# Sparse attention: index products in float32r halves, a ring for the scores, and the search's bracket on GpSimd

**Profile.** One profiled execution on the slowest core, in us unless ns is written; L12 is line 12 of the kernel. 1 busy time (PEld: TensorE's weight loads), 2 busy tenths in 40 slices (PEclk: granted clock), 3 DMA queues, 4 the chain that ended last, 5 costly groups with the idle time before them and its releaser, 6 DMA issues. The chain is left out here.

```text
span 6533.6 us, 79784 instructions
## 1 busy us (share of the span) xinstructions
PE 5883.1 (90%) x25717; PEld 3491.1 (53%) x25717; DVE 3718.7 (57%) x10807; ACT 2857.3 (44%) x6063; POOL 92.3 (1%) x172
## 2 busy tenths in 40 slices
PE   5999999999899997678888999999999999987998
PEld 2444444444466765445555555566666666743444
DVE  1111111111265554888889898888888888363554
ACT  1222222222254544445555666666666665421332
POOL 0000000000000000000000000000000000000000
PEclk8999999999899999789999999999999999988999
DMA  3111111111500002111100000000000000123443
GB/s 131 43 45 55 43 45 55 43 45 50 151 30 28 33 28 83 36 42 32 34 17 7 12 7 12 7 7 12 7 7 7 7 3 5 53 101 107 153 154 115
DMA packets 215253, 301.97 MB, mean 46 GB/s; under 512 B 38115, under 2 KB 169891, under 8 KB 213731
## 3 DMA queue, kind: packets, MB, share of 16 engines
q1 hardware_dynamic: 202514, 256.85, 12.3%
q0 software_dynamic: 12368, 40.71, 1.6%
HBM read 189.98 MB, written 120.08 MB: 47 GB/s over the span
## 5 line engine op out<-in xcount | busy, mean ns | idle before, releaser
L453 PE MATMUL t_zp<-t_w,t_xT 128*128 128x512 f32 (+1 forms) x3696 | 1444.4, 551 | 42.5 <-DVE t_w L406 42.5
L1008 PE MATMUL p_SC<-p_ikT,p_iq 128*128 128x512 f32 (+3 forms) x2272 | 1103.2, 590 | 251.2 <-DVE p_mc L1152 248.8
L453 PEld LDWEIGHTS t_zp<-t_w,t_xT 128*128 128x128 f32 x3696 | 662.9, 192 | 779.2 <-issue 736.4
L1035 PEld LDWEIGHTS p_OP<-p_bv,p_PT 128*128 128x128 f32 x6336 | 870.2, 198 | 387.5 <-issue 343.3
L1084 ACT ACTIVATE p_relu<-p_SC 128x512 f32<-128x512 f32 (+3 forms) x1136 | 629.7, 564 | 612.9 <-PE p_SC L1008 513.2
L999 PE MATMUL p_SC<-p_bkT,p_bq 128*128 128x512 f32 (+3 forms) x1728 | 847.6, 573 | 20.9 <-DVE p_mc L1152 20.6
L1008 PEld LDWEIGHTS p_SC<-p_ikT,p_iq 128*128 128x128 f32 x2272 | 418.0, 196 | 817.4 <-DVE p_mc L1152 462.5
L1035 PE MATMUL p_OP<-p_bv,p_PT 128*128 128x64 f32 x6336 | 835.4, 275 | 9.8 <-ACT p_PT L1075 9.7
L288 ACT ACTIVATE t_z<-t_zp,t_rstd 128x512 f32<-128x512 f32 (+1 forms) x231 | 146.6, 635 | 1312.1 <-PE t_zp L453 1312.1
L1075 ACT ACTIVATE p_PT<-p_TP 128x512 f32<-128x512 f32 (+3 forms) x864 | 485.1, 562 | 483.0 <-PE p_TP L1025 481.7
L1220 DVE TENSOR_SCALAR_CACHE_REDUCE p_Y<-p_X,p_col 128x1024 bf16<-128x1024 f32 (+7 forms) x624 | 686.2, 1104 | 1.8 <-issue 0.3
(11 more groups left out here) (254 smaller groups left out, 5403.0 us busy)
## 6 DMA issues: line engine op xcount, KB each, us to landing
scr_qkT<-t_qT SPq DMA_DIRECT2D x33, 960.0 KB, 3.7
scr_part<-w_o POOLq DMA_DIRECT2D x96, 198.0 KB, 2.2
f_part<-scr_part SPq DMA_DIRECT2D x32, 594.0 KB, 4.7
t_x<-in_x_prompt SPq DMA_DIRECT2D x32, 512.0 KB, 3.8
f_gate<-scr_gate SPq DMA_DIRECT2D x32, 512.0 KB, 7.8
f_x<-in_x_prompt SPq DMA_DIRECT2D x32, 512.0 KB, 3.5
out_y_p<-f_y POOLq DMA_DIRECT2D x32, 512.0 KB, 6.8
p_iq<-scr_qkT SPq DMA_DIRECT2D x120, 128.0 KB, 2.8
```

The source lines that it names most:

```text
L453: mm = pe.matmul(zp[(NZ * p + c) % 2][:, 0:n], xT[:, p, k, :], w[:, k, a:a + n], start=(k == 0), stop=(k == KD - 1))
L1008: pe.matmul(bank(ring["I", t, k])[:, 0:w], iq[:, t % 2, h, :], ikT[:, 512 * c:512 * c + w], start=True, stop=True).then_inc(s_ready, 1)
L1035: mm = pe.matmul(OP[n % 2][:, 0:HD], PT[:, m % 2, b, :], bv[:, 4 * g + b, s * HD:(s + 1) * HD], start=(g == 0 and b == 0), stop=(last and ...
```

**Starting point.**

| | us |
|---|---|
| median of 3 runs | 6540.11 |
| the three runs | 6540.11, 6575.42, 6534.53 |
| span of the profiled execution | 6533.6 |
| busy in it: TensorE (PE) | 5883.1 (90%) |
| VectorE (DVE) | 3718.7 (57%) |
| ScalarE (ACT) | 2857.3 (44%) |
| GpSimd (POOL) | 92.3 (1%) |

**Reference program.**

```python
def _dsa_attend(q, qi, wi, pos_q, k, v, ki, topk):
    dots = jnp.einsum('nthd,nsd->ntsh', qi.astype(f32), ki.astype(f32)) * IDX_DIM ** -0.5
    score = jnp.einsum('ntsh,nth->nts', jax.nn.relu(dots), wi.astype(f32)) * IDX_HEADS ** -0.5
    score = jnp.where(admissible[None], score, -jnp.inf)
    _, sel = lax.top_k(score, topk)
    ...
    s = jnp.einsum('ntkgd,ntjkd->ntkgj', qg, kg) * HEAD_DIM ** -0.5
    s = jnp.where(sel_ok[:, :, None, None, :], s, -jnp.inf)
    p = jax.nn.softmax(s, axis=-1)
    return jnp.einsum('ntkgj,ntjkd->ntkgd', p, vg).reshape(N, T, B_Q)
```

**Modification.** Four things change. In the projection, the turned index queries and keys are also split into a high half (a copy rounded to float32r) and a low half (what is left); the keys' two halves are stacked on the 128 partitions, where the same 64 rows stood twice before, and all go through a scratch array of their own. Each index product becomes two float32r products into the same bank, low and high queries against the stacked keys (no factor 0.5 in the ReLU any more). The scores, which had three buffers of 4096 columns, get a ring of nine pieces of 1024. From the ninth tile on, the chain between two counts moves from VectorE to GpSimd, which works column by column: VectorE waits for it (`aimed`) ahead of each count, and GpSimd for the count (`counted`).

```diff
         qT = sb("qT", [P, 2, TW])
+        halves = sb("halves", [P, 2, XW], F32R)
...
+                sp.wait_ge(halves_out, 2 * (2 * u + p + 1))
+                sp.dma_start(scr["halves"][bass.ts(t, P), :], halves[:, p, :].bitcast(F32)).then_inc(qT_stored[p], 16)
...
+            def split(u, p, src, i, high, low, low_src):
+
+                dve.tensor_copy(high, src).then_inc(high_out, 1)
+                dve.wait_ge(high_out, 2 * (2 * u + p) + i + 1)
+                same = high if i == 0 else high[HD:P, :]
+                dve.tensor_tensor(low, low_src, same, ALU.subtract).then_inc(halves_out, 1)
+
             def qT_out(u, p, start=False):
                 for i in range(4):
                     n = 4 if i < 3 else T_N - 12
                     dve.wait_ge(z_turned, 4 * (2 * u + p) + i + 1)
                     if i == 0 and not start:
-                        dve.wait_ge(qT_stored[p], 16 * u)
-                    dve.tensor_copy(qT[:, p, i * 512:i * 512 + n * P],
-                                    tp[i % 2][:, 0:n, :].rearrange("q a b -> q (a b)")).then_inc(qT_ready, 1)
+                        dve.wait_ge(qT_stored[p], 32 * u)
+                    turned = tp[i % 2][:, 0:n, :].rearrange("q a b -> q (a b)")
+                    if i == 0:
+                        split(u, p, turned, 0, halves[:, p, 0:4 * P], halves[:, p, 4 * P:8 * P], turned)
+                    if i == 3:
+                        both = halves[:, p, 8 * P:9 * P]
+                        split(u, p, turned[:, 2 * P:3 * P], 1, both, both[HD:P, :], turned[HD:P, 2 * P:3 * P])
+                    dve.tensor_copy(qT[:, p, i * 512:i * 512 + n * P], turned).then_inc(qT_ready, 1)
...
+    FAR_TILE = 8
     first_step = [0, 0, 0]
     for t in range(2, NT):
         n = len(pieces(t))
-        first_step.append(first_step[-1] + 79 + SLOW_STEPS + (COUNTS + n if n > 1 else 0))
+        first_step.append(first_step[-1] + SLOW_STEPS + (79 if t < FAR_TILE else 6 + n))
+
+    RING = 9
+
+    def home(n, c0, w):
+
+        at = c0 % PIECE
+        return (first_exp[n] + c0 // PIECE) % RING, slice(at, at + w)
+
+    free_after = {}
+    pieces_of = [(n, i) for n in range(NH) for i in range(first_exp[n + 1] - first_exp[n])]
+    for q, (n, i) in enumerate(pieces_of[:-RING]):
+        free_after[pieces_of[q + RING]] = first_chunk[n] + min(2 * i + 2, n_chunks(tile_of(n)))
...
-        S = sb("S", [P, 3, SEQ])
+        S = sb("S", [P, RING, PIECE])
...
+            def aim(t):
+                L = P * (t + 1)
+                pool.wait_ge(stats, 4 * (t - 2) + 1)
+                link(two(c(MU, 2), signs[:, 0:2], c(SUM), ALU.mult, 1.0 / L, ALU.mult))
+                pool.sem_inc(centred, 1)
+                tell(pool.tensor_copy(c(V + 2, 2), search[:, t, 4:6]))
+                pool.wait_ge(stats, 4 * (t - 2) + 2)
+                link(two(c(SD), c(POS), 2 * 1.2533141 / L, ALU.mult, None, ALU.bypass))
+                for s in range(2):
+                    tell(two(c(V + s), signs[:, 4 + s:5 + s], c(SD), ALU.mult, c(MU + s), ALU.add))
+                tell(two(c(W), search[:, t, 0:1], c(SD), ALU.mult, c(MU), ALU.add))
+                link(two(c(W_1), search[:, t, 1:2], c(SD), ALU.mult, c(MU_), ALU.add))
+                pool.sem_inc(aimed, 1)
+
+            def bracket(minus_w, w, over):
+
+                tell(two(c(PEN), over, 0.0, ALU.is_lt, 1.0e30, ALU.mult))
+                tell(two(c(PEN_1), over, 0.0, ALU.is_gt, 1.0e30, ALU.mult))
+                link(two(c(W_3), over, -1.0, ALU.mult, None, ALU.bypass))
+                tell(two(c(V), minus_w, c(PEN), ALU.add, c(V), ALU.min))
+                tell(two(c(V_1), w, c(PEN_1), ALU.add, c(V_1), ALU.min))
+                tell(two(c(V_2), over, c(PEN), ALU.add, c(V_2), ALU.min))
+                link(two(c(V_3), c(W_3), c(PEN_1), ALU.add, c(V_3), ALU.min))
+
+            def narrow(t, k):
+                pool.wait_ge(counted, COUNTS * (t - FAR_TILE) + k + 1)
+                link(two(c(CN_JUNK), c(CN), c(CN + 1), ALU.add, c(CN + 2), ALU.add))
+                tell(two(c(CNT), c(CN_JUNK), c(CN + 3), ALU.add, None, ALU.bypass))
+                link(two(c(W_2), c(CN_JUNK), c(CN + 3), ALU.add, AIM, ALU.subtract))
+                if k == COUNTS - 1:
+                    link(two(c(DEV), c(W_2), c(W_2), ALU.mult, None, ALU.bypass))
+                    link(two(c(BAD), c(DEV), 16.0, ALU.is_gt, None, ALU.bypass))
+                    pool.sem_inc(asked, 1)
+                    return
+                bracket(c(W), c(W_1), c(W_2))
+                if k == 0:
+                    link(two(c(DEV), c(W_2), c(SD), ALU.mult, None, ALU.bypass))
+                    tell(two(c(W), search[:, t, 2:3], c(DEV), ALU.mult, c(W), ALU.add))
+                    link(two(c(W_1), search[:, t, 3:4], c(DEV), ALU.mult, c(W_1), ALU.add))
+                else:
+                    if k == 1:
+                        pool.wait_ge(stats, 4 * (t - 2) + 4)
+                        link(two(c(ZF, 2), c(Z, 2), 0.5, ALU.mult, P * (t + 1) / 2 - AIM, ALU.add))
+                        for z in range(2):
+                            bracket(signs[:, 16 + 2 * z:17 + 2 * z], signs[:, 17 + 2 * z:18 + 2 * z], c(ZF + z))
+                    tell(two(c(DS), c(V), c(V_1), ALU.add, None, ALU.bypass))
+                    link(two(c(DS_1), c(V_2), c(V_3), ALU.add, None, ALU.bypass))
+                    link(pool.tensor_tensor(c(RS), c(DS_1), signs[:, 0:1], ALU.pow))
+                    link(two(c(ST), c(V_2), c(RS), ALU.mult, c(DS), ALU.mult))
+                    tell(two(c(W), c(ST), -1.0, ALU.mult, c(V), ALU.add))
+                    link(two(c(W_1), c(ST), c(V), ALU.subtract, None, ALU.bypass))
+                pool.sem_inc(aimed, 1)
+
+            pool.wait_ge(const_in, 128)
+            for t in range(FAR_TILE, NT):
+                aim(t)
+                for k in range(COUNTS):
+                    narrow(t, k)
...
+                for part in range(2):
+                    for a in range(2):
+                        for s in range(2):
+                            sp.dma_start(iq[a * HD:(a + 1) * HD, p, part, s:8:2, :],
+                                         scr["halves"][t * P + s * HD:t * P + (s + 1) * HD, 4 * P * part:4 * P * (part + 1)]
+                                         .rearrange("p (s c) -> p s c", c=P)).then_inc(iq_in[p], 16)
...
-                pe.matmul(bank(ring["I", t, k])[:, 0:w], iq[:, t % 2, h, :], ikT[:, 512 * c:512 * c + w],
-                          start=True, stop=True).then_inc(s_ready, 1)
+                to, keys = bank(ring["I", t, k])[:, 0:w], ikT[:, 512 * c:512 * c + w].bitcast(F32R)
+
+
+                pe.matmul(to, iq[:, t % 2, 1, h, :].bitcast(F32R), keys, start=True, stop=False)
+                pe.matmul(to, iq[:, t % 2, 0, h, :].bitcast(F32R), keys, start=False, stop=True).then_inc(s_ready, 1)
...
-                if g == 0 and n >= 3:
-                    dve.wait_ge(p_turned, first_chunk[n - 2])
+                if g % 2 == 0 and (n, g // 2) in free_after:
+                    dve.wait_ge(p_turned, free_after[n, g // 2])
                 dve.wait_ge(s_ready, r + 1)
                 cols = slice(512 * g, 512 * g + w)
-                dve.tensor_tensor_reduce(S[:, n % 3, cols], SC[r % 4][:, 0:w], bias[:, cols], -SCALE, -FAR,
+                i, at = home(n, 512 * g, w)
+                dve.tensor_tensor_reduce(S[:, i, at], SC[r % 4][:, 0:w], bias[:, cols], -SCALE, -FAR,
...
             def centre(t):
                 L = P * (t + 1)
+                if t >= FAR_TILE:
+                    return
...
-                dve.tensor_tensor(x[:, L - P:L], x[:, L - P:L], causal[:, :], ALU.add)
+                dve.tensor_tensor(x[:, L - P:L], x[:, L - P:L], causal[:, :], ALU.add).then_inc(barred, 1)
+                if t >= FAR_TILE:
+                    dve.wait_ge(barred, t - 1)
+                    return
...
             def count(t, k, i):
                 a, w = pieces(t)[i]
                 n = len(pieces(t))
+                if t >= FAR_TILE and i == 0:
+                    dve.wait_ge(aimed, COUNTS * (t - FAR_TILE) + k + 1)
                 passed_ = dve.tensor_scalar(G[:, a:a + w], X[:, t % 2, a:a + w], c(W + 1), None, ALU.is_gt, ALU.add,
                                             accum_out=c(CN + i) if n > 1 else c(CNT))
                 if i < n - 1:
                     return
+                if t >= FAR_TILE:
+                    passed_.then_inc(counted, 1)
+                    return
                 link(passed_)
-                if n > 1:
-                    link(dve.tensor_scalar(c(CN_JUNK, n), c(CN, n), 1.0, None, ALU.mult, ALU.add, accum_out=c(CNT)))
                 if k == COUNTS - 1:
                     link(dve.tensor_scalar(c(DEV), c(CNT), -AIM, None, ALU.add))
...
             def mask(t, i):
                 a, w = pieces(t)[i]
+                if t >= FAR_TILE and i == 0:
+                    dve.wait_ge(counted, COUNTS * (t - FAR_TILE + 1))
```

(58 more changed lines are left out.)

**Estimate beforehand.** TensorE bounds the late stretch, then VectorE; TensorE bounds the projection. 6540 less 185 (ninth tile on) less 15 (earlier tiles) plus 45 (projection) gives 6385 us, range 6190 to 6570.

**After the run.** Slower: a run takes 10.6% more time than it did.

The changed kernel takes 7238.99 us (median of 4 runs, 7234.66 to 7241.53) against 6539.01 us for the kernel before: a ratio of 1.106, 95% interval 1.1037 to 1.1082. It is slower by 700 us, where 155 us of gain were forecast. The profiled execution's span is 7236.0 us.

The account below looks back on a forecast made before the run.

Parts of the forecast that it names:

- GpSimd's price per operation: Chain between two counts, from the ninth tile on: 0.2 to 0.25 us per GpSimd operation, 3.5 to 4 us a count.
- Some 2 us of other work cover the chain: Between counts, other VectorE work hides some 2 us of GpSimd's chain; about 2 us of stall remain, eating the 30 us saved.
- TensorE sets the pace of the late stretch: Late sparse stage: TensorE, busy 335.95 of 350.00 us, is the limit; lightening it makes VectorE the limit at 320 of 350.
- The halving of the price: Index products: two float32r passes cost half of one float32 product, so about 57 us of TensorE's late stretch go.
- The 2,300 us over which the 8% were spread: From the ninth tile on: the late stretch's 8% gain applied to 2,300 us, giving 185 us.
- The halves in the projection: Projection: two operations go before the copy of turned queries, about 1.4 us in each of 33 tiles, 45 us lost.
- The way to the other side: Slow GpSimd chain stalls VectorE 5 us at each of 190 counts, about 6700 us; slower by over 1% given 0.15.

**Why the prediction was wrong.**

**The main cause.** After each count of the search the next threshold now comes from GpSimd, and VectorE, which runs in order, stands still until it is there: 168 times, 5.7 us each, 962.2 us in all. With the chain put back on VectorE and the rest of the change kept, the kernel took 6559.31 us instead of 7238.99; with the chain on GpSimd and nothing else changed, it took 7215.43 us (one run) instead of 6540. The profiled spans of the first two differ by 680.0 us (6556.0 and 7236.0): VectorE is busy for 303.5 us less (3471.1 against 3774.6) and idle for 983.5 us more, of which 962.2 are the waits for the chain. By place, 646.5 of the 680 us lie in the sparse stage and 31.6 behind it, where TensorE's granted clock stood at 0.50 in 50 us that had 0.93; what lowered it there is open.

**GpSimd's price per operation was too low.** The prediction took 0.2 to 0.25 us for an operation on one column, from a memset of 108 ns, and 3.5 to 4 us for a chain. Measured: 0.35 us on average (median 0.29), 0.57 for the power that stands in for the reciprocal; 5.9 us for the sixteen operations of an undisturbed chain, and waits of up to 11 us after the second count with its two further brackets. The memset was no measure for them: no tensor-scalar operation of the chain took less than 0.19 us. With the bracket's seven operations issued twice the kernel took 7662.42 us (one run): each further operation in the chain cost 0.34 us of wait.

**"Some 2 us of other work cover the chain" failed worse.** About 2 us of stall were forecast, 5.7 came. Where only a score eviction lies between two counts, 0.69 us are covered. Where a weighted add of 1.28 us lies there too, it makes the chain longer, for GpSimd's operations don't get through beside it. In the kernel after, GpSimd's tensor-scalar operations with no VectorE operation beside them took at most 0.38 us, and so did those beside a score eviction, which reads PSUM and SBUF; the 167 that ran mainly beside a weighted add, which reads two SBUF arrays, took 1.0 us on average and up to 1.75. Timelines of VectorE and GpSimd there:

```profile
5871.37 1.28 DVE L1305 SCALAR_TENSOR_TENSOR p_X<-p_relu,p_iw,p_X 128x1024 f32<-128x1024 f32 x1 [0.78 <-ACT p_relu L1200]
```
```profile
5871.56 1.51 POOL L1007 TENSOR_TENSOR p_col<-p_col,p_signs 128x1 f32<-128x1 f32 x1
```

The power that takes 0.57 us elsewhere ends 0.42 us after the add does. With all pieces of a count put into one slot, so that more work lay between counts, waits fell from 962.2 to 585.9 us and the time to 6974.85 us, but GpSimd's mean went from 352 to 406 ns. That VectorE's operations with two SBUF inputs and GpSimd's exclude each other is what the Trainium skill says in "SBUF — State Buffer", section "SBUF: two separate sides": the pair of ports that the two share is a lock, held for the whole instruction. The traces agree on GpSimd's side (0.57 to 1.51 us); on VectorE's they show hardly a price (an add of 1024 columns takes 1288 ns with GpSimd at work beside it, 1283 without).

**"TensorE sets the pace of the late stretch" was a misreading.** The prediction saw TensorE busy 96% and VectorE 86%, and gave the halved index products 185 us. The halving of the price was right (0.46 us for a product of 512 columns instead of 0.86 at full clock), the gain was not: with float32r and VectorE's own chain, the sparse stage shrank by 51 us (float32r and the ring together; the ring, which the prediction gave no term, was not tried by itself), and with only one pass for each index product the kernel took 6547.78 us, no different from 6559.31 with two. In the late stretch VectorE's busy time rose from 300 to 310 of 350 us, 3% of pace where 8% was forecast, and earlier tiles gave less: 36 of the 51 us lie in the last eight tiles. The 2,300 us over which the 8% were spread were too few besides; in the trace of before the searches from the ninth tile on run from 2904 to 5538 us. Of VectorE's idle time a faster TensorE shortens one wait, that for the index ReLUs; it held 82.4 us in the whole stage and gave back 44. The others stood at fixed places of VectorE's order and hardly moved: with two passes and with one, 64.0 us each for ScalarE's second statistic, 34.5 and 33.1 for the first, 108.4 and 91.9 for the attention scores. The waits of the kernel before, VectorE's for the ReLUs and TensorE's for VectorE, could have hinted at it:

```profile
DVE p_X L1185 <- ACT p_relu L1084: 82.4, 110, 2.5
```
```profile
PE p_SC L1008 <- DVE p_mc L1152: 248.8, 189, 5.8
```

TensorE waited 248.8 us for VectorE to empty score buffers, though only 12.6 of them in the late stretch that the prediction read.

**The halves in the projection** were forecast at 45 us and cost 75.6: with the chain on VectorE the sparse stage begins that much later. TensorE's wait for the copied queries, before and after:

```profile
PE t_tp L439 <- DVE t_qT L386: 12.3, 32, 0.4
```
```profile
PE t_tp L458 <- DVE t_qT L406: 55.5, 33, 1.8
```

The difference, 43 us, is the 45 us of the forecast. For another 30 us TensorE was at work: from 150 us to the end of the projection (1710 before, 1783 after) the same 4295 matmul records are busy for 1511.6 us instead of 1481.7, at a granted clock of 0.96 instead of 0.99. The prediction had no term for that.

**The way to the other side was named and its price halved.** It had 0.4 us for an operation, 7 us for a chain and 5 us for a wait, and those are close. But 190 waits of 5 us, less the 1.9 us of work that each replaces, are 589 us and a time of about 7130 us, and it ended at 6700. What takes the 430 us between, it doesn't say; they are close to the 14% of the late stretch in which VectorE stood idle, taken over the whole stage. The waits came on top instead: the other waits kept their places, and the gain from float32r that the forecast counted on was not there.

**What to carry to other kernels.**

A chain of tiny dependent steps is a latency, not a load. Moving it to an idle engine frees the busy one only if that engine has enough other work, earlier in its own order, to cover the slower chain; otherwise it trades 1.9 us of work for 5.7 us of standing. Before taking a busy share for the bound, look at who waits for whom: an engine that is 96% busy and waits for one that is 86% busy can be paced by it all the same.

**What the runs showed of the hardware.**

- With the granted clock at 1.00, four float32 passes of 512 columns took TensorE from 5207.14 us to the next start at 5208.86 in the kernel before, 0.43 us each (two passes make a product); a float32r pass is followed by the next after 0.23 us (5901.75 and 5901.98 in the kernel after).
- GpSimd's operations on one column last 0.29 us in the median and VectorE's 0.16 to 0.22 us. Single ones of GpSimd's took up to 2.2 us, all of those over 0.6 us beside VectorE operations that read two SBUF arrays; VectorE's weighted adds lasted 1288 ns beside GpSimd's operations and 1283 without.
- TensorE's clock in the late sparse stage fell with every cut in its work and the time hardly moved: 0.99 before, 0.96 with two float32r passes, 0.92 with one, at 1.0023 and 1.0026 of the time before.
- Behind the sparse stage TensorE's granted clock stood at 0.50 for 50 us in the kernel after, in the one with GpSimd's chain alone and in the one with the doubled bracket, and at 0.93 at the same place of the kernel before and of the one with all pieces of a count together. What lowers it is open.
